# Forgetting attention in five breaks a group instead of eight, with row blocks packed into full PSUM banks

**Profile.** How to read it: one execution, slowest core, us unless ns; L and a number is a source line. 1 busy time by engine, 2 the same in 40 slices (tenths; PEclk the granted TensorE clock), 3 DMA queues, 4 the chain that set the end, 5 groups by cost and what they waited for, 6 DMA issues and landing times.

```text
span 3365.2 us, 49294 instructions
## 1 busy us (share of the span) xinstructions
PE 3291.6 (98%) x16876; PEld 2713.3 (81%) x16876; DVE 1575.7 (47%) x2852; ACT 948.9 (28%) x1951; POOL 2114.0 (63%) x2084
## 2 busy tenths in 40 slices
PE   8999999999999999999999999999999999999997
PEld 6788788887778788887888778888878877788886
DVE  6544531105544542107574753543476656434525
ACT  2133211102133211103332541443132335324421
POOL 7756577766756577766566556545866575564555
PEclk9999999999999999999999999999999999999998
DMA  3212222222211122222222212121222222122121
GB/s 139 88 63 75 75 100 88 99 100 89 88 63 70 69 99 100 96 91 101 76 85 78 88 63 100 63 76 66 98 79 88 75 93 83 63 89 75 63 86 65
DMA packets 40033, 281.44 MB, mean 84 GB/s; under 512 B 4832, under 2 KB 5344, under 8 KB 6464
## 3 DMA queue, kind: packets, MB, share of 16 engines
q1 hardware_dynamic: 38880, 277.96, 23.3%
q10 hardware_dynamic: 992, 1.31, 0.1%
HBM read 277.16 MB, written 2.10 MB: 83 GB/s over the span
## 4 chain that ended last, share of the span: by engine, by line
PE 87%; DVE 7%; issue 3%; ACT 2%; POOL 1%; DMA 0%; DVEq 0%; ACTq 0%; SPq 0%; POOLq 0%
PE banks L401 21%; PE banks L403 21%; PE banks L402 21%; PE banks L666 2%; PE banks L667 2%; PE banks L668 2%; PE banks L444 2%; PE banks L446 2%; PE banks L445 2%; PE banks L959 1%; PE banks L946 1%; PE banks L638 1%; PE banks L937 1%; PE banks L884 1%; PE banks L857 1%
## 5 line engine op out<-in xcount | busy, mean ns | idle before, releaser
L364 POOL TENSOR_SCALAR whi<-raw 128x512 fp32r<-128x512 f32 x1040 | 730.5, 712 | 1217.9 <-PE banks L403 998.5
L369 POOL TENSOR_TENSOR wlo<-raw,whi 128x512 fp32r<-128x512 f32 x1040 | 1428.9, 1384 | 0.0
L401 PE MATMUL banks<-xhi,whi 128*128 128x512 f32 x2832 | 1128.9, 399 | 27.1 <-POOL wlo L369 18.6
L403 PE MATMUL banks<-xhi,wlo 128*128 128x512 f32 x2832 | 1107.1, 391 | 0.0
L402 PE MATMUL banks<-xlo,whi 128*128 128x512 f32 x2832 | 1105.5, 390 | 0.0
L401 PEld LDWEIGHTS banks<-xhi,whi 128*128 128x128 f32 x2832 | 533.6, 188 | 151.0 <-issue 41.1
L403 PEld LDWEIGHTS banks<-xhi,wlo 128*128 128x128 f32 x2832 | 533.1, 188 | 114.2
L402 PEld LDWEIGHTS banks<-xlo,whi 128*128 128x128 f32 x2832 | 534.0, 189 | 108.5 <-issue 1.9
L401 PE MATMUL banks<-yhi,whi 128*128 128x512 f32 x544 | 213.3, 392 | 8.8 <-POOL wlo L369 5.1
L403 PE MATMUL banks<-yhi,wlo 128*128 128x512 f32 x544 | 211.8, 389 | 0.0
L402 PE MATMUL banks<-ylo,whi 128*128 128x512 f32 x544 | 211.8, 389 | 0.0
(11 more groups left out here) (278 smaller groups left out, 4288.5 us busy)
## 6 DMA issues: line engine op xcount, KB each, us to landing
raw<-weights SPq DMA_DIRECT2D x260, 1024.0 KB, 4.8
x<-x_in SPq DMA_DIRECT2D x4, 512.0 KB, 8.2
out<-merged SPq DMA_DIRECT2D x1, 2048.0 KB, 7.2
rot<-const SPq DMA_DIRECT2D x1, 512.0 KB, 11.6
rot<-const ACTq DMA_DIRECT2D x1, 512.0 KB, 3.6
wide_mask<-const ACTq DMA_DIRECT2D x1, 384.0 KB, 5.1
wide_mask<-const SPq DMA_DIRECT2D x1, 256.0 KB, 12.2
cst<-const SPq DMA_DIRECT2D x1, 232.0 KB, 9.5
```

What stands on the lines that cost most here:

```text
L364: pool.tensor_scalar(whi[p][:, w], raw[p][:, w], 1.0, 1.0, ALU.mult, ALU.mult).then_inc(s("hi_written"), 1)
L369: return pool.tensor_tensor(wlo[p][:, w], raw[p][:, w], whi[p][:, w].bitcast(F32), ALU.subtract)
L401: pe.matmul(dst, whi[p][:, w], hi[:, k, :], start=start and i == 0, stop=False)
L403: mm = pe.matmul(dst, wlo[p][:, w], hi[:, k, :], start=False, stop=stop and last_k)
```

**Timings so far.**

| | before |
|---|---|
| time, median of 3 (lowest to highest) | 3370.18 us (3367.25 to 3370.76) |
| profiled execution: its time, its span | 3366.98 us, 3365.2 us |
| TensorE matmul busy (PE) | 3291.6 us, 98% |
| TensorE weight load busy (PEld) | 2713.3 us, 81% |
| GpSimd busy (POOL) | 2114.0 us, 63% |
| VectorE busy (DVE) | 1575.7 us, 47% |
| ScalarE busy (ACT) | 948.9 us, 28% |
| chain that ended last, share of TensorE | 87% |
| mean granted TensorE clock | 0.995 of full |

**Reference program.**

```python
def forgetting_attention_branch(q, k, v, f_logit, z, f_bias):
    ...
    log_f = jax.nn.log_sigmoid((f_logit + f_bias).astype(jnp.float32))
    cum = jnp.transpose(jnp.cumsum(log_f, axis=1), (0, 2, 1))
    scale = HEAD_DIM ** -0.5
    outs = []
    for i in range(s // FOX_BLOCK):
        start, end = i * FOX_BLOCK, (i + 1) * FOX_BLOCK
        sc = jnp.einsum('bqhd,bkhd->bhqk', q[:, start:end], k[:, :end]).astype(jnp.float32) * scale
        sc = sc + cum[:, :, start:end, None] - cum[:, :, None, :end]
        causal = (start + jnp.arange(FOX_BLOCK))[:, None] >= jnp.arange(end)[None, :]
        sc = jnp.where(causal[None, None], sc, -jnp.inf)
        probs = jax.nn.softmax(sc, axis=-1).astype(v.dtype)
        outs.append(jnp.einsum('bhqk,bkhd->bqhd', probs, v[:, :end]))
    out = jnp.concatenate(outs, axis=1)
    return out.reshape(b, s, FOX_HEADS * HEAD_DIM) * jax.nn.silu(z)
```

**Modification.** A group has five breaks instead of eight. Row blocks are packed so that every break fills a bank of 512 columns a head, from one or two row blocks (`FOX_STOPS`). The eight half waves of a group are put between the breaks in runs of 2, 1, 2, 2 and 1 (`FOX_FILL`). The query-key wave of the second pair, formerly the first half waves of the loop, runs as a whole wave into banks 0 and 1 before the loop, and all later waves move up by one. On ScalarE and VectorE all half waves of a run but the last are read out before the turn and the exponentials; the last one behind the exponentials, as before.

```diff
-PAIRS = 8
-STEPS = GROUPS * PAIRS
...
+FOX_STOPS = (((0, 0), (0, 2)), ((0, 3),), ((0, 1), (1, 1)), ((1, 0), (1, 2)), ((1, 3),))
+FOX_FILL = ((0, 1), (2,), (3, 4), (5, 6), (7,))
+NSTOPS = len(FOX_STOPS)
+STEPS = GROUPS * NSTOPS
+ROWS = GROUPS * UNITS
...
 def fox_kind(w):
 
     g, i = divmod(w, 4)
-    if w >= 14:
-        return "gate", w - 14
-    return (("pair", 2 * g + 1), ("z", g), ("pair", 2 * g + 2), ("v", g + 1))[i]
+    if w >= 13:
+        return "gate", w - 13
+    return (("z", g), ("pair", 2 * g + 2), ("v", g + 1), ("pair", 2 * g + 3))[i]
...
+                def fox_turn(k):
+                    for h in range(2):
+                        pe.wait_ge(s("fox_weights"), ROWS * L + fox_first(k) + len(fox_parts(k)) * (h + 1))
+                        if k:
+                            pe.wait_ge(s("fox_pt"), 2 * STEPS * L + 2 * k + h - 1)
+                        for c, i, at, w in fox_parts(k):
+                            for b in range(at, at + w, P):
+                                mm = pe.transpose(psum[:, 6 + h, b:b + P], pr2[:, h, b:b + P], ident)
+                        mm.then_inc(s("fox_turned"), 1)
...
                 def half_wave(w, half):
 
-                    n, p = fox + 2 + w, w % 2
+                    n, p = fox + 3 + w, (w + 1) % 2
                     if half == 0:
-                        start_wave(n, p, banks=False)
-
-                    pe.wait_ge(drained[1 - p], n + p + half + 1)
+                        start_wave(n, p, banks=w == 0)
+
+                    if w:
+                        pe.wait_ge(drained[1 - p], n + p + half + 1)
...
                 fox_scores(0)
+                wave_t(fox + 2, 0, xhi, xlo)
                 for k in range(STEPS):
-                    g, m = divmod(k, PAIRS)
-                    half_wave(fox_wave(g, m), m % 2)
-                    fox_turn(2 * k)
-                    fox_turn(2 * k + 1)
+                    g, j = divmod(k, NSTOPS)
+                    for m in FOX_FILL[j]:
+                        half_wave(4 * g + m // 2, m % 2)
+                    fox_turn(k)
                     if k:
                         fox_output(k - 1)
                     if k + 1 < STEPS:
...
+                def fox_expo(k):
+                    for u, h, at, w in fox_rows(k):
+                        act.wait_ge(s("fox_max"), ROWS * L + fox_first(k) + len(fox_parts(k)) * (h + 1))
...
+                        act.activation(pr2[:, h, at:at + w], psum[:, 4 + h, at:at + w], ACT.Exp, scale=-1.0,
+                                       bias=st2[:, 1, c:c + 1], accum_out=st2[:, 2, c:c + 1]).then_inc(s("fox_probs"), 1)
...
                 for k in range(STEPS):
-                    g, m = divmod(k, PAIRS)
-                    fox_turned_out(2 * k)
-                    fox_turned_out(2 * k + 1)
+                    g, j = divmod(k, NSTOPS)
+                    for m in FOX_FILL[j][:-1]:
+                        half_out(4 * g + m // 2, m % 2)
+                    fox_turned_out(k)
                     if k + 1 < STEPS:
-                        fox_expo(2 * k + 2)
-                        fox_expo(2 * k + 3)
-                    half_out(fox_wave(g, m), m % 2)
-                    if m == 0 and g:
+                        fox_expo(k + 1)
+                    m = FOX_FILL[j][-1]
+                    half_out(4 * g + m // 2, m % 2)
+                    if j == 0 and g:
                         fox_y_hi(g - 1)
...
                 for k in range(STEPS):
-                    g, m = divmod(k, PAIRS)
+                    g, j = divmod(k, NSTOPS)
+                    for m in FOX_FILL[j][:-1]:
+                        half_low(4 * g + m // 2, m % 2)
                     if k + 1 < STEPS:
-                        fox_maxima(2 * k + 2)
-                        fox_maxima(2 * k + 3)
-                        fox_divide(2 * k + 2)
-                        fox_divide(2 * k + 3)
-                    if m == 0 and g:
+                        fox_maxima(k + 1)
+                        fox_divide(k + 1)
+                    if j == 0 and g:
                         fox_gated(g - 1)
-                    if m == 1 and g:
+                    if j == 1 and g:
                         split_y(fox_y[(g - 1) % 2], "fox", L * GROUPS + g - 1, g - 1)
-                    half_low(fox_wave(g, m), m % 2)
+                    m = FOX_FILL[j][-1]
+                    half_low(4 * g + m // 2, m % 2)
```

More of the change, by code:

```diff
@@ L72, in tiles, with fox_parts, fox_first, fox_rows @@
     return [t + i for t in order for i in range(2)]
-PAIRS = 8
-STEPS = GROUPS * PAIRS
[L79 to L87, removed]
+FOX_STOPS = (((0, 0), (0, 2)), ((0, 3),), ((0, 1), (1, 1)), ((1, 0), (1, 2)), ((1, 3),))
[3 more added lines that the diff above has]
+ROWS = GROUPS * UNITS
+def fox_parts(k):
+    at, parts = 0, []
+    for c, i in FOX_STOPS[k % NSTOPS]:
+        parts.append((c, i, at, (i + 1) * P))
+        at += (i + 1) * P
+    return parts
+def fox_first(k):
+    g, j = divmod(k, NSTOPS)
+    return UNITS * g + 2 * sum(len(stop) for stop in FOX_STOPS[:j])
+def fox_rows(k):
+    n = len(fox_parts(k))
+    return [(fox_first(k) + n * h + e, h, at, w) for h in range(2) for e, (c, i, at, w) in enumerate(fox_parts(k))]
 def fox_kind(w):
     g, i = divmod(w, 4)
-    if w >= 14:
-        return "gate", w - 14
-    return (("pair", 2 * g + 1), ("z", g), ("pair", 2 * g + 2), ("v", g + 1))[i]
+    if w >= 13:
+        return "gate", w - 13
+    return (("z", g), ("pair", 2 * g + 2), ("v", g + 1), ("pair", 2 * g + 3))[i]
 SWA_WAVES = (("kv", 0), ("q", 0), ("gate", 0), ("kv", 1), ("q", 1), ("z", 0), ("kv", 2), ("q", 2), ("z", 1), ("gate", 1),
@@ L927, in fox_scores @@
                 def fox_scores(k):
-                    pair, i = divmod(k, QB)
-                    if i == 0:
-                        pe.wait_ge(s("fox_split"), 2 * (2 * GROUPS * L + pair + 1))
+                    g, j = divmod(k, NSTOPS)
+                    if j in (0, 2):
+                        pe.wait_ge(s("fox_split"), 2 * (2 * GROUPS * L + 2 * g + (j == 2) + 1))
                     if k:
-                        pe.wait_ge(s("fox_probs"), 2 * STEPS * L + 2 * k)
-                    w = (i + 1) * P
@@ L935, in fox_scores @@
-                    part = fox_pair[pair % 2]
+                        pe.wait_ge(s("fox_probs"), ROWS * L + fox_first(k))
                     for h in range(2):
[L937 to L947, removed]
+                        for c, i, at, w in fox_parts(k):
+                            part, q, dst = fox_pair[c][h], slice(i * P, (i + 1) * P), psum[:, 4 + h, at:at + w]
+                            pe.matmul(dst, part[:, Q_HL, q], part[:, K_HH, 0:w], start=True, stop=False)
+                            mm = pe.matmul(dst, part[:, Q_HS, q], part[:, K_LC, 0:w], start=False, stop=True)
@@ new lines, in fox_scores @@
+                        mm.then_inc(s("fox_scores"), 1)
+                def fox_turn(k):
[3 more added lines that the diff above has]
+                            pe.wait_ge(s("fox_pt"), 2 * STEPS * L + 2 * k + h - 1)
+                        for c, i, at, w in fox_parts(k):
+                            for b in range(at, at + w, P):
+                                mm = pe.transpose(psum[:, 6 + h, b:b + P], pr2[:, h, b:b + P], ident)
+                        mm.then_inc(s("fox_turned"), 1)
@@ L949, in fox_output @@
                 def fox_output(k):
-                    g, m = divmod(k, PAIRS)
-                    r, i = fox_unit(2 * k)
-                    if m == 0:
+                    g, j = divmod(k, NSTOPS)
+                    if j == 0:
                         pe.wait_ge(s("fox_read"), L * GROUPS + g + 1)
                         pe.wait_ge(drained[1], fox + 4 * g + 4)
+                        if g == 0:
+                            pe.wait_ge(drained[0], fox + 6)
                     pe.wait_ge(s("fox_pt"), 2 * STEPS * L + 2 * k + 2)
[L957 to L961, removed]
+                    for c, i, at, w in fox_parts(k):
+                        for b in range(i + 1):
+                            for h in range(2):
+                                mm = pe.matmul(psum[64 * h:64 * h + 64, c, i * P:(i + 1) * P],
+                                               fox_v[g % 2][:, b, (2 * c + h) * 64:(2 * c + h + 1) * 64],
+                                               pt2[:, (2 * k + h) % 4, at + b * P:at + (b + 1) * P], start=b == 0, stop=b == i)
@@ L989, in _ @@
                 half_wave(4 * GROUPS, 1)
-                for half in range(2):
-                    half_wave(4 * GROUPS + 1, half)
                 pe.wait_ge(s("fox_read"), (L + 1) * GROUPS + 1)
@@ L1398, in pair_high @@
                     if pair >= 2 and not keys:
-                        act.wait_ge(s("fox_scores"), 2 * STEPS * L + 8 * (pair - 1))
+                        act.wait_ge(s("fox_scores"), 2 * STEPS * L + 2 * NSTOPS * (pair // 2 - 1) + (10 if pair % 2 else 6))
                     own.begin()
@@ L1417, in _, with fox_turned_out @@
```

(88 more changed lines are left out.)

**Estimate beforehand.** TensorE was taken as the limit in the forgetting-attention stage; a gain of about 12.5 us against a loss of about 22 us made it net 9 us slower: 3379 us, 8 in 10 between 3368 and 3389.

**Effect.** Run time went up by 0.52%.

| | before | after |
|---|---|---|
| time, median of 5 | 3370.47 us | 3387.07 us (3385.52 to 3387.95) |
| ratio to before, 95% interval | | 1.0052 (1.0038 to 1.0065) |
| profiled execution: its time, its span | 3366.98 us, 3365.2 us | 3387.95 us, 3386.2 us |
| attention stage, layer 1 and layer 2 | 288.78, 288.78 us | 296.94, 296.93 us |

The stage is counted from the start of the last product of the projection before it to the start of the first product of the projection after it. It grew by 8.16 us in the first layer and 8.15 in the second, 16.3 us together; the medians differ by 16.6 us. So all but some 0.3 us of the loss lies in the changed stage. (The two profiled spans differ by more, 21.0 us: the profiled execution of the new kernel is the slowest of its five, and that of the kernel before, 3366.98 us, took less than any of its five.)

The account below looks back on a forecast made before the run.

Parts of the forecast that it names:

- fewer breaks: Attention stage, TensorE: 24 of 64 breaks go at about 0.45 us each, about 11 us; with the copied-values wait, 12.5 us gained.
- new waits: Second half waves of runs wait for their bank: 2.3 us in three groups a layer, 1.3 us six times; about 22 us.
- wait for copied values: Attention stage, before the first half wave: this wait of 1.7 us was to go.
- the refill at the transposes: Part of a break's cost beyond the two pauses of about 0.33 us each, raising the estimate to 0.45 us.
- The chain: Query read-out behind four exponentials instead of two: drained about 7.6 us after the half wave starts, 7.8 with semaphores.
- The other side of the forecast: ScalarE and VectorE drain the banks some 2 us sooner, waits vanish, 12.5 us gain stands alone: 3358 us; faster, 0.12.

**Why the forecast of a slower kernel was right, and by how much it fell short.**

The forecast was 3379 us, 9 us slower: 12.5 us gained from fewer breaks, some 22 us lost in new waits. The kernel took 3387.07 us, 16.6 us slower, because twelve half waves waited for their bank, 24 us in all, with 3 us of slow clock behind two of these waits, and the fewer breaks and the wait that went gave back only 10.7 us. Both mechanisms of the forecast were the right ones. It fell some 7 us short, and its three errors all went the same way: a stretch of slow clock that had no term (3.0 us), waits that were reckoned too short (2.5 us) and a gain that was reckoned too large (1.8 us).

**The main cause of the loss.** Half waves (24 products of 512 columns, or 48 of 256 for values) write two banks in turn, so one may start only when the half wave two before it has been read out. In the new kernel ScalarE and VectorE read out the last half wave of a run behind the exponentials of the next break, and where the next run holds two half waves, the second has only the first, 5.45 us of products, to hide that behind; before, a break of about 2 us lay between as well. Per layer three value halves lost 2.50 us each to the wait and three z halves 1.51 us (runs of 13.71 and 12.42 us, where equal runs without the wait take 11.21 and 10.91). With the same breaks, but queries and keys read out ahead of the exponentials, the waits went but for 0.25 us at each value half, and the kernel took 3358.33 us beside 3367.95 us for the kernel before.

**The gain from fewer breaks.** I put a break at 0.45 us beyond its work and the wait for copied values at 1.7 us, 12.5 us in all. The two stages lost 27.0 us to waits and slow clock (the sum below) and grew by 16.3, so 10.7 us remain as the gain; 1.7 of it is the wait, which did vanish, and 9.0 us over 24 breaks is 0.37 us each. That is little more than the two pauses of 0.17 us in every break, which the profile lists; I had added some 0.12 us for the refill at the transposes, a term that no run shows by itself; the measured 0.37 us leaves 0.03 for it. The kernel with the read-outs moved ahead gives the size by another way: its two stages are 9.2 us shorter than before, and with its six remaining waits of 0.25 us that is 10.7 us again.

**The waits themselves.** A wait was forecast at 2.3 us at the value halves and 1.3 at the z halves; they cost 2.50 and 1.51 us. The chain was sized well: the first product of the value half was forecast 7.8 us into the run and started 7.86 us into it (2126.50 to 2134.36), and that of the z half comes 6.83 us into its run; against a cover of 5.45 us that is 2.4 and 1.4 us. The missing 0.1 us is the restart: the first three products after a wait take 0.46 us at the value halves where three of 256 columns take 0.36 in the stream, and 0.80 us at the z halves where three of 512 take 0.68. The count, six and six, was exact. By the timelines the packing of two row blocks into one break adds 1.04 us of the wait, for it puts four exponentials instead of two ahead of the read-out: the copies of the queries start 2.60 us into the half wave instead of 1.56. That share was read from the traces and not run by itself.

**What was not foreseen.** After the third wait of each layer TensorE ran on at half its clock for about 3.5 us, and that run took 15.19 us instead of 13.71: 1.48 us a layer, 3.0 us in all. The forecast had no term for it. In the kernel with the queries alone read out ahead of the exponentials that wait is gone, and the same run takes 11.47 us at full clock; so the slow stretch hangs on the wait. Windows of that place in the changed kernel; the columns are the length, busy time of matmuls, weight loads, VectorE, ScalarE and GpSimd, each with its number of instructions, then the granted clock, the DMA share and GB/s:

```profile
2260.00:2262.00 2.00, 0.00 (x0) 0.00 (x0) 1.38 (x2) 1.62 (x4) 1.75 (x3) 1.00 0.00 0
2262.00:2264.00 2.00, 1.81 (x10) 1.81 (x11) 0.65 (x1) 1.05 (x2) 2.00 (x3) 0.69 0.03 8
2264.00:2266.00 2.00, 2.00 (x12) 2.00 (x11) 0.72 (x2) 0.00 (x0) 2.00 (x3) 0.50 0.00 0
2266.00:2268.00 2.00, 2.00 (x18) 2.00 (x18) 0.00 (x0) 0.00 (x0) 1.59 (x2) 0.96 0.00 0
```

TensorE executes nothing in the first window, which is the wait; the clock is 0.69 and then 0.50 of full in the two after it, and nearly full in the fourth.

**The sum.** 15.00 us (six value halves at 2.50), 9.06 us (six z halves at 1.51) and 2.96 us of slow clock are 27.0 us of loss; less 10.7 us of gain, by the kernel with the read-outs moved ahead, that is 16.3 us, which is what the two stages grew by. The other side of the forecast, that the read-outs would come in time and the waits vanish, is what that kernel then showed: the saving was there, and the order of the read-outs on two engines withheld it. That its time, 3358.33 us, equals the 3358 us named for that case is luck: the saving was 9.6 us and not 12.5, and the kernel before took 2.5 us less beside it.

**What to carry to other kernels.**

Merging breaks takes away not only their fixed cost (here 0.37 us each) but also their work as cover for whatever must be read out in the meantime. Before work is packed, go through every bank that is used in turn and ask: how long after the last break is it read out, what stands ahead of the read-out on its engine, and how much work is left to hide it. Where the read-out is on the path and the softmax behind it has slack, read out first: here that was worth 12.7 us a layer, 25.5 us of 3387, for no change in the work. Then look whether the read-out holds instructions that do not read the bank, as the two constants here do (1.3 us of a wait by the timeline, not tried).

**What the runs showed of the hardware.**

The waits at the value halves were equal, 2.2 us by the profile and 2.6 us between product starts, but only the third of each layer was followed by a lower clock. Products of that place, timeline of TensorE:

```profile
2259.58 0.39 PE L416 MATMUL banks<-xhi,wlo 128*128 128x512 f32 x1
2262.19 0.38 PE L457 MATMUL banks<-whi,xhi 128*128 128x256 f32 x1 [2.22 <-DVEq L2185]
...
2262.53 0.28 PE L459 MATMUL banks<-wlo,xhi 128*128 128x256 f32 x1
2262.65 0.31 PE L457 MATMUL banks<-whi,xhi 128*128 128x256 f32 x1
...
2263.19 0.41 PE L457 MATMUL banks<-whi,xhi 128*128 128x256 f32 x1
2263.40 0.41 PE L458 MATMUL banks<-whi,xlo 128*128 128x256 f32 x1
...
2266.30 0.28 PE L457 MATMUL banks<-whi,xhi 128*128 128x256 f32 x1
2266.41 0.28 PE L458 MATMUL banks<-whi,xlo 128*128 128x256 f32 x1
```

Products of 256 columns start 0.12 us apart before and after, and 0.21 us apart between 2262.8 and 2266.2: the lower of the two levels, 1.2 instead of 2.4 GHz. The Trainium skill, "TensorE: Matmul & The Clock Gate", Part 1, gives a spacing of columns divided by 1.2 GHz for the lower level. For 256 columns that makes an estimate of 0.213 us, and the trace agrees with 0.21. The drop came with the third wait in both layers, and with none of the other ten waits; why that one, no run here shows.
